# Reordering the launch of a fused encoder layer: x tiles first, modulation chunks summed on VectorE, first row rounded in halves

## The chip, the core and the metric

The kernel is one program on one core of a Trainium2 chip. The metric is the device time of one execution in microseconds (us), as the median of the runs. An execution's time is a little longer than the span in its profile, which counts from the first to the last instruction.

## What is computed

The layer takes x (1024 tokens by 1024 channels) and one conditioning vector c:

```python
c_act = silu(c)
sh_m, sc_m, g_m, sh_f, sc_f, g_f = split(c_act @ w_ada + b_ada, 6)
u = layer_norm(x) * (1 + sc_m) + sh_m
z = u @ w_in                  # pooling, attention, convolution and gate inputs
...                           # three mixer branches, merged by sigmoid gates, @ w_o
x = layer_norm(ALPHA * x + g_m * mix_out, ln_mix_g, ln_mix_b)
u = layer_norm(x) * (1 + sc_f) + sh_f
h = square(relu(u @ w_ff1 + b_ff1))
x = layer_norm(ALPHA * x + g_f * (h @ w_ff2 + b_ff2), ln_ff_g, ln_ff_b)
```

All is float32. The change concerns the first four lines: the shift sh_m and the scale sc_m (2 x 1024 numbers), the normalised and transposed x, and the first columns of z. A matrix product of float32 numbers is made of three products of rounded parts: each operand is cut into a high part (rounded to the type fp32r) and a low part (the rest), and hi x hi, hi x lo and lo x hi are added up in PSUM.

## The kernel before

Each engine runs one list of instructions written out by hand, and the lists are tied by semaphores; an instruction that waits holds up all that stands behind it on its engine. SP issues nearly all loads, on one queue, in the order in which they are written (lines 518 to 549).

The launch has these pieces.

**The x tiles.** x comes as eight tiles of 128 tokens (512 KB each). For each tile VectorE (DVE) takes the statistics (`stats`, L1392 to L1395), ScalarE (ACT) takes a root (L950), DVE makes the scale and bias (`scale_bias`, L1400 and L1401), ACT normalises (L955), TensorE (PE) transposes in eight pieces of 128x128 (`transpose_x`, L2127) and ACT copies the result from PSUM to `x_t` (`save_tile`). The last tile is normalised and copied by DVE instead (L1420, L1486). `x_t` holds x by channel: eight rows of 128 channels by 1024 tokens, called activation rows here.

**The modulation.** The columns of w_ada come in twelve chunks of 512 columns (2 MB each), the first four in two halves. Chunks 0 and 1 hold the shift, 2 and 3 the scale; the first half of the modulation columns (activation rows 0 to 3) needs chunks 0 and 2, the second half chunks 1 and 3. Chunks 0 and 2 are multiplied on PE with c_act as the stationary operand (`row_chunk`, L2083), which gives a row of 512 numbers; ACT copies it to SBUF (`save_ada_row`), and four products of one column turn it into columns (`row_columns`, L2097). Chunks 1 and 3 are summed by DVE, eight multiply-adds of 128x512 each, into an accumulator (`add_rows`, L1434 and L1445), and PE sums over the partitions (L2099). DVE adds the bias columns (`mixer_columns`, L1471 and L1473). The bias columns are transposed by PE from `rows_a` and copied into `cols` by DVE (L1416, L1417).

**Modulated rows.** For each activation row k ACT computes x_t * scale + shift into one of two buffers `u_tmp` (L988), the high part is rounded out of it (`act_hi`, on ACT, L934, or for row 0 on DVE, L1478), and DVE takes the low part as a difference (`cut_u_lo`, L1481, into `act_lo`, which lies over `x_t`).

**Weight blocks.** The columns of w_in come in blocks of 128 columns (512 KB each). ACT rounds a block (`cut_hi`), DVE takes its low part (`cut_lo`, L1386). Blocks 0 and 1 have a raw buffer each; block 2 has its own high and low parts but uses block 0's raw buffer again, so that its load waits for block 0's low part.

**First products.** Blocks 0, 1 and 2 are multiplied with the activation rows as these come (`rows_part`): per block and row six products of 512 tokens, three for each half of the tokens (`product`, L2063 to L2065). Rows 0 to 3 of the three blocks come first, then PE's sums of chunks 1 and 3, then rows 4 to 7. From block 3 on a block is multiplied with all eight rows in one go.

The later chunks (4 to 11), the later blocks and everything else follow behind that. Far behind, the biases of the second layer norm and of the MLP are loaded under two semaphores, `ln_in` and `ff2b_in`.

```python
            pe.wait_ge(w_lo_done, 1)
            for k in range(2):
                rows_part(0, k)
            ...
            for k in range(4):
                rows_part(2, k)
            row_columns(1)
            row_columns(3)
            for k in range(4, 6):
                for n in (1, 0, 2):
                    rows_part(n, k)
```

## Time and profile before

| | us |
|---|---|
| median of 3 runs | 1424.09 |
| lowest and highest run | 1423.28, 1426.13 |
| profiled execution | 1423.2 |
| its span | 1421.4 |
| PE busy in the span | 1393.2 |
| DVE busy | 968.6 |
| ACT busy | 645.6 |

The span is one execution taken by the hardware profiler. Busy time counts what an engine's instructions took; a matmul's end is modelled, so that consecutive matmuls overlap in the listing and their spacing is the difference of their starts. PEclk is the share of TensorE's full clock that was granted in a stretch. "Idle before <- X" names what ended an engine's idle time. A few matmul records can be missing from a trace.

### The profile page before, as it was taken

The numbers are of one execution on the slowest core, as the hardware profiler recorded it, in microseconds if no ns is written. First come the engines' busy times: TensorE is split into PE (matmuls) and PEld (weight loads), VectorE is DVE, ScalarE is ACT, GpSimd is POOL, SyncE is SP. The second block draws the span as 40 slices with busy tenths as digits, with TensorE's granted clock in tenths as the row PEclk, the third lists the DMA queues.
The fourth block names the chain that finished last, engine by engine and source line by source line (L and its number), as shares of the span: only waits on it lengthen the run. The fifth ranks groups of instructions, "written<-read, shape, count | busy, mean of one in ns | idle before, by whom it ended". The sixth has DMA issues, their size and how long they took to land.

```text
span 1421.4 us, 17299 instructions
## 1 busy us (share of the span) xinstructions
PE 1393.2 (98%) x6522; PEld 1149.8 (81%) x6522; DVE 968.6 (68%) x1340; ACT 645.6 (45%) x914; POOL 418.3 (29%) x453
## 2 busy tenths in 40 slices
PE   7799999999999999999999999999999999999996
PEld 3688888888888888888888888888888888888885
DVE  4788677776479936464768797556566736437787
ACT  5512587787641124101617764443345535343251
POOL 1006355556655000000024326443444200001315
PEclk9899999999999999999999999999999999999998
DMA  9775465665474222763622555444445968456361
GB/s 349 264 255 172 144 184 166 186 179 156 151 243 156 96 97 90 238 193 93 220 84 89 196 174 193 148 139 143 158 160 210 313 263 292 165 214 237 118 223 60
DMA packets 159083, 256.42 MB, mean 180 GB/s; under 512 B 11352, under 2 KB 81422, under 8 KB 159000
## 3 DMA queue, kind: packets, MB, share of 16 engines
q1 hardware_dynamic: 144152, 204.97, 43.1%
q0 software_dynamic: 14848, 50.34, 10.6%
q8 instruction: 52, 0.85, 0.3%
q14 instruction: 31, 0.25, 0.1%
HBM read 182.36 MB, written 68.71 MB: 177 GB/s over the span
## 4 chain that ended last, share of the span: by engine, by line
PE 92%; DVE 4%; DMA 1%; ACT 1%; issue 1%; SPq 1%; DVEq 0%; ACTq 0%
PE ps L2063 24%; PE ps L2065 24%; PE ps L2064 24%; PE ps L2212 12%; PE ps L2252 2%; PE ps L2277 2%; PE ps L2262 2%; DVE part_lo L1920 1%; DMA mid<-in_x_dram 1%; PE ps L2402 0%; DVE q L1981 0%; DMA k_raw<-tw_scratch 0%; DVE bn L1392 0%; ACT part_hi L934 0%; PE ps L2127 0%
## 5 line engine op out<-in xcount | busy, mean ns | idle before, releaser
L2063 PE MATMUL ps<-act_hi,w_hi 128*128 128x512 f32 (+1 forms) x480 | 187.8, 391 | 8.9 <-DVE act_lo L1481 8.9
L1920 DVE TENSOR_TENSOR part_lo<-k_raw,part_hi 128x1024 fp32r<-128x1024 f32 x112 | 148.2, 1352 | 56.2 <-ACT part_hi L934 53.0
L2064 PE MATMUL ps<-act_lo,w_hi 128*128 128x512 f32 (+1 forms) x480 | 185.2, 386 | 0.0
L2065 PE MATMUL ps<-act_hi,w_lo 128*128 128x512 f32 (+1 forms) x480 | 185.1, 386 | 0.0
L2063 PE MATMUL ps<-part_hi 128*128 128x512 f32 x448 | 174.3, 389 | 0.0
L2064 PE MATMUL ps<-part_lo,part_hi 128*128 128x512 f32 x448 | 174.3, 389 | 0.0
L2065 PE MATMUL ps<-part_hi,part_lo 128*128 128x512 f32 x448 | 174.3, 389 | 0.0
L934 ACT ACTIVATE part_hi<-k_raw 128x1024 fp32r<-128x1024 f32 x112 | 116.4, 1059 | 111.4 <-DMA k_raw<-tw_scratch 49.4
L2063 PEld LDWEIGHTS ps<-act_hi,w_hi 128*128 128x128 f32 x480 | 91.4, 190 | 27.8 <-issue 5.9
L1386 DVE TENSOR_TENSOR w_lo<-w_raw,w_hi 128x1024 fp32r<-128x1024 f32 x51 | 64.5, 1266 | 67.0 <-ACT w_hi L934 67.0
L2064 PEld LDWEIGHTS ps<-act_lo,w_hi 128*128 128x128 f32 x480 | 91.5, 191 | 18.6 <-issue 1.0
L2065 PEld LDWEIGHTS ps<-act_hi,w_lo 128*128 128x128 f32 x480 | 91.3, 190 | 18.0
L2212 PE MATMUL ps<-act_hi,w_lo 128*128 128x512 f32 x240 | 99.8, 416 | 0.0
L1310 ACT ACTIVATE h_buf<-h_buf,cols 128x1024 f32<-128x1024 f32 x28 | 32.3, 1152 | 145.6 <-DVE h_buf L1915 145.6
L2064 PEld LDWEIGHTS ps<-part_lo,part_hi 128*128 128x128 f32 x448 | 84.1, 188 | 17.5
L2063 PEld LDWEIGHTS ps<-part_hi 128*128 128x128 f32 x448 | 84.1, 188 | 17.5
L2065 PEld LDWEIGHTS ps<-part_hi,part_lo 128*128 128x128 f32 x448 | 84.1, 188 | 17.3
L2212 PE MATMUL ps<-act_hi,w_hi 128*128 128x512 f32 x240 | 95.2, 397 | 0.1
L2212 PE MATMUL ps<-act_lo,w_hi 128*128 128x512 f32 x240 | 94.3, 393 | 0.0
L934 ACT ACTIVATE w_hi<-w_raw 128x1024 fp32r<-128x1024 f32 x52 | 54.7, 1052 | 85.1 <-PE ps L2065 85.0
L893 POOL TENSOR_TENSOR resid<-resid,q 128x512 f32<-128x512 f32 x16 | 25.2, 1609 | 218.8 <-DVE q L1981 218.8
L2063 PE MATMUL ps<-act_hi,set_hi 128*128 128x512 f32 x224 | 87.1, 389 | 0.0
(260 smaller groups left out, 3196.9 us busy)
## 6 DMA issues: line engine op xcount, KB each, us to landing
k_raw<-h_scratch SPq DMA_DIRECT2D x112, 256.0 KB, 4.5
w_raw<-in_w_in_dram SPq DMA_DIRECT2D x42, 512.0 KB, 4.3
ada<-in_w_ada_dram SPq DMA_DIRECT2D x8, 2048.0 KB, 9.7
tw_rows<-in_w_ff_dram POOLq DMA_DIRECT2D x64, 256.0 KB, 4.2
tw_scratch<-tw_sum POOLq DMA_DIRECT2D x32, 512.0 KB, 3.4
h_scratch<-h_sum POOLq DMA_DIRECT2D x64, 256.0 KB, 3.3
k_raw<-tw_scratch SPq DMA_DIRECT2D x64, 256.0 KB, 5.4
pair_raw<-in_w_ff_dram SPq DMA_DIRECT2D x13, 1024.0 KB, 6.6
```

What stands on the lines that cost most here:

```text
L893: nc.gpsimd.tensor_tensor(row, row, quad[:, t % 4, :], ALU.add).then_inc(quad_added, 1)
L934: return nc.scalar.activation(out, in_, ACT.Copy, **kw)
L1310: nc.scalar.activation(row, row, ACT.Relu, bias=cols[:, R_FF1 + n:R_FF1 + n + 1]).then_inc(relu_done, 1)
L1386: nc.vector.tensor_tensor(lo[:, :, :], w_raw[n % 2][:, :, :], f(hi[:, :, :]), ALU.subtract)\
L1920: nc.vector.tensor_tensor(part_lo[s][:, :, :], k_raw[rs][:, :, :], f(part_hi[s][:, :, :]), ALU.subtract)\
L2063: nc.tensor.matmul(out, sh, mh, start=first, stop=False)
L2064: nc.tensor.matmul(out, sh, ml, start=False, stop=False)
L2065: return nc.tensor.matmul(out, sl, mh, start=False, stop=last)
L2212: ins = nc.tensor.matmul(ps[:, hz % 2, :], s, v, start=kk == 0, stop=kk == 23)
L2252: ins = nc.tensor.matmul(ps[:, 4 + part, 0:n], qs[s][:, h, t * P:(t + 1) * P], kd[s][:, term, h, ks], start=term == 0, stop=term == 1)
L2262: ins = nc.tensor.transpose(banks(6)[:, cs], probs[b % 2][:, cs], ident[:, :])
L2277: ins = nc.tensor.matmul(ps[:, 2 + b % 2, 0:2 * P], vs[s][:, t + 1 - nb + m, h * P:(h + 1) * P], pt[:, b % 2, m, :, :], start=m == 0, stop ...
```

## The change

- **Order of loads.** SP issues all eight x tiles first, then the small biases, then the halves of chunk 0 and of chunk 2, weight blocks 0 and 1, chunk 1, block 2 and chunk 3. Block 2 gets a raw buffer of its own (`third_raw`), and its load waits for the sixth transposed tile only.
- **Tiles.** Statistics and scales go tile by tile rather than in pairs. ACT normalises and copies all eight tiles.
- **Chunks.** Chunk 2 and the first half of chunk 0 are summed on DVE, each chunk into an accumulator of its own (`total`, `add_row`); the late half of chunk 0 still goes through PE as a row. Chunks 1 and 3 have accumulators of their own too, and their multiply-adds are interleaved. The biases are not added by DVE: PE transposes them straight into the accumulation group of the columns (`bias_columns`), and the sums add to them, so that DVE only copies the shift and adds 1 to the scale. The copy of `cols` moves behind the low part of row 1.
- **First rows.** For rows 0 and 4 ACT rounds x_t * scale + shift straight into `act_hi` in two halves of 512 tokens (`round_x`), while DVE computes the same into `u_tmp` (`modulate_first`) for the low part. ACT rounds the other rows as before.
- **Products.** PE takes the products with the high part of a row (which need no low part) for the blocks first and those with the low part behind them (`high_part`, `low_part`), for each row. The sum of chunk 1 moves ahead of block 2's row 3.
- **Fillers.** PE transposes the identity matrix into a free bank four times ahead of the sums of chunks 0 and 2, and eight times behind them (`keep_active`).
- **Far behind**, `ff2b_in` is merged into `ln_in`, with the counts raised.

```diff
+FIRST_CHUNKS = (0, 2, 1, 3)
...
+    third_raw = at("third_raw", [P, KT, P], f32, 84 * KB)
...
+    total = {0: partial[2], 2: partial[0], 1: at("total1", [P, HALF], f32, X + 74 * KB),
+             3: at("total3", [P, HALF], f32, X + 78 * KB)}
...
             def load_block(n):
-                if n >= 2:
+                if n == 2:
+                    sp.wait_ge(z_done, 6)
+                elif n >= 3:
                     sp.wait_ge(w_lo_done, n - 1)
...
             def load_ada(i):
                 if i == 3:
...
+                    sp.wait_ge(head_ps_done, 3)
+                if 3 <= i < 7:
+                    sp.wait_ge(partial_done, FIRST_CHUNKS.index(i - 3) + 1)
...
             sp.dma_start(c_raw[:, :], c[0].rearrange("(p k) -> p k", k=8)).then_inc(c_in, 16)
-            load_ada_half(0, 0)
-            load_x(range(2))
-            load_ada_half(0, 1)
-            load_x(range(2, 4))
+            load_x(range(ST))
...
-            load_ada_half(2, 0)
-            load_x(range(4, 6))
-            load_ada_half(2, 1)
-            load_x(range(6, ST))
+            load_ada(0)
+            load_ada(2)
             load_block(0)
+            load_block(1)
             load_ada(1)
-            load_block(1)
+            load_block(2)
             load_ada(3)
-            load_block(2)
...
             pool.wait_ge(gate_in, 32)
-            pool.wait_ge(ff2b_in, 16)
+            pool.wait_ge(ln_in, 48)
             nc.gpsimd.tensor_tensor(ff2_bias[:, :], ff2_bias[:, :], gate_ff[:, :], ALU.mult).then_inc(ff2b_scaled, 1)
             pool.wait_ge(ff2b_scaled, 1)
-            pool.wait_ge(ln_in, 32)
...
-            for i in range(0, ST, 2):
+            for i in range(ST):
...
+                if i >= 1:
+                    norm(i - 1, i - 1, mid[:, i - 1, :])
+                if i >= 2:
+                    save_tile(i - 2)
+            act.wait_ge(norm_ready, ST)
+            nc.scalar.activation(mid[:, ST - 1, :], mid[:, ST - 1, :], ACT.Identity, bias=neg_mean[:, ST - 1:ST],
+                                 scale=rstd[:, ST - 1:ST]).then_inc(norm_end, 1)
+            act.wait_ge(head_ps_done, 3)
+            copy(ada_row, ps[0:1, 0, :]).then_inc(head_sb_done, 1)
+            for i in (ST - 2, ST - 1):
+                save_tile(i)
+            cut_hi(0)
+            cut_hi(1)
...
-                if k >= 1:
-                    act.wait_ge(u_step, 2 * k)
-                    copy(act_hi[:, k, :], u_tmp[k % 2][:, :]).then_inc(u_step, 1)
+                act.wait_ge(u_step, 2 * k + 1)
+                copy(act_hi[:, k, :], u_tmp[k % 2][:, :]).then_inc(u_step, 1)
+
+            def round_x(k):
+                for h in range(2):
+                    cs = slice(h * HALF, h * HALF + HALF)
+                    nc.scalar.activation(act_hi[:, k, cs], x_t[:, k, cs], ACT.Identity, bias=mod[:, k:k + 1],
+                                         scale=mod[:, KT + k:KT + k + 1]).then_inc(u_step, 1)
 
             act.wait_ge(mod_done, 1)
             act.wait_ge(x_copied, ST)
-            for k in range(3):
+            round_x(0)
+            for k in range(1, 4):
                 modulate_x(k)
-            cut_hi(1)
-            modulate_x(3)
             cut_hi(2)
             act.wait_ge(mod_done, 2)
-            for k in range(4, KT):
+            round_x(4)
+            for k in range(5, KT):
                 modulate_x(k)
...
+            row_step = {}
+
+            def add_row(i, k):
+
+                if k % 4 == 0:
+                    dve.wait_ge((ada_in, ada_end_in)[k // 4][i % 3], 16 * (i // 3 + 1))
+                out, row, scalar = total[i][:, :], ada[i % 3][:, k, :], c_act[:, k:k + 1]
+                if k == 0:
+                    ins = nc.vector.tensor_scalar(out, row, scalar, None, ALU.mult)
+                else:
+                    dve.wait_ge(dve_step, row_step[i])
+                    ins = nc.vector.scalar_tensor_tensor(out=out, in0=row, scalar=scalar, in1=out,
+                                                         op0=ALU.mult, op1=ALU.add)
+                if k == (3 if i == 0 else 7):
+                    ins.then_inc(partial_done, 1)
+                else:
+                    steps[0] += 1
+                    row_step[i] = steps[0]
+                    ins.then_inc(dve_step, 1)
+
+            for t in range(ST):
+                dve.wait_ge(x_in[t], 16)
+                stats(mid[:, t, :], t)
+                if t >= 1:
+                    scale_bias(t - 1, t - 1)
+            for k in range(4):
+                add_row(0, k)
+            scale_bias(ST - 1, ST - 1)
...
             def mixer_columns(h):
-                dve.wait_ge(cols_done, 1)
                 dve.wait_ge(reduced, 2 * h + 2)
...
+                shift, scale = slice(4 * h, 4 * h + 4), slice(KT + 4 * h, KT + 4 * h + 4)
+                nc.vector.tensor_copy(mod[:, shift], ps[:, 6 + h, shift])
+                nc.vector.tensor_scalar_add(mod[:, scale], ps[:, 6 + h, scale], 1.0).then_inc(mod_done, 1)
+
+            def modulate_first(k):
+                dve.wait_ge(x_copied, ST)
+                dve.wait_ge(mod_done, k // 4 + 1)
+                link(nc.vector.tensor_scalar(u_tmp[0][:, :], x_t[:, k, :], mod[:, KT + k:KT + k + 1], mod[:, k:k + 1],
+                                             ALU.mult, ALU.add))
...
+            for k in range(KT):
+                add_row(2, k)
+            cut_lo(0)
             mixer_columns(0)
-            dve.wait_ge(z_done, ST)
-            nc.vector.tensor_copy(x_t[:, :, (ST - 1) * P:ST * P], tile_banks(ST - 1)).then_inc(x_copied, 1)
-            cut_lo(0)
+            modulate_first(0)
+            cut_lo(1)
             cut_u_lo(0)
             cut_u_lo(1)
-            cut_lo(1)
+            dve.wait_ge(head_ps_done, 2)
+            nc.vector.tensor_copy(cols[:, 0:ROWS_A], ps[:, 7, PIECE:PIECE + ROWS_A])
+            nc.vector.tensor_copy(cols[:, ROWS_A:ROWS_A + ROWS_C], ps[:, 7, PIECE + P:PIECE + P + ROWS_C])\
+                .then_inc(cols_done, 1)
+            for k in range(4):
+                add_row(1, k)
             cut_u_lo(2)
-            start_chunk(1)
             cut_u_lo(3)
-            end_chunk(1)
             cut_lo(2)
-            ada_chunk(3)
+            for k in range(4):
+                add_row(1, k + 4)
+                add_row(3, k)
+            for k in range(4, KT):
+                add_row(3, k)
             mixer_columns(1)
+            modulate_first(4)
...
+            def bias_columns(h):
+                nc.tensor.matmul(ps[:, 6 + h, 0:16], rows_a[R_ADA:R_ADA + 16, :], ident[0:16, 0:16],
+                                 start=True, stop=False)
+
+            def sum_columns(i):
+
+                pe.wait_ge(partial_done, FIRST_CHUNKS.index(i) + 1)
                 for m in range(4):
                     out, ms = ps[:, 6 + i % 2, 4 * i + m:4 * i + m + 1], slice(m * P, (m + 1) * P)
-                    if i in (0, 2):
-                        ins = nc.tensor.matmul(out, ada_row[i][:, ms], ones_row[0:1, 0:1], start=True, stop=True)
-                    else:
-                        ins = nc.tensor.matmul(out, partial_of(i)[:, ms], ones_row[:, 0:1], start=True, stop=True)
+                    ins = nc.tensor.matmul(out, total[i][:, ms], ones_row[:, 0:1], start=False, stop=i >= 2 and m == 3)
...
-            pe.wait_ge(head_sb_done, 2)
-            row_chunk(0, 0)
-            transpose_x(0)
-            transpose_x(1)
-            row_chunk(0, 1).then_inc(head_ps_done, 1)
-            transpose_x(2)
-            transpose_x(3)
+            for i in range(5):
+                transpose_x(i)
             pe.wait_ge(small_in, SMALL_ROWS)
...
-            row_columns(0)
+            bias_columns(0)
             transpose_x(5)
-            row_chunk(2, 1).then_inc(head_ps_done, 1)
+            pe.wait_ge(head_sb_done, 2)
+            pe.wait_ge(ada_end_in[0], 16)
+            for k in range(4, 8):
+                ins = nc.tensor.matmul(ps[0:1, 0, :], c_act[:, k:k + 1], ada[0][:, k, :], start=k == 4, stop=k == 7)
+            ins.then_inc(head_ps_done, 1)
             transpose_x(6)
-            row_columns(2)
             transpose_x(7)
 
-            def rows_part(n, k):
+            def keep_active(n):
+                for m in range(n):
+                    nc.tensor.transpose(ps[:, 0, m % 4 * P:(m % 4 + 1) * P], ident[:, :], ident[:, :])
+
+            pe.wait_ge(head_sb_done, 3)
+            for m in range(4):
+                nc.tensor.matmul(ps[:, 6, m:m + 1], ada_row[:, m * P:(m + 1) * P], ones_row[0:1, 0:1],
+                                 start=False, stop=False)
+            keep_active(4)
+            sum_columns(0)
+            sum_columns(2)
+            keep_active(8)
+
+            def high_part(n, k):
+                hi, lo = w_part(n, k)
+                for h in range(2):
+                    if k % 4 == 0:
+                        pe.wait_ge(u_step, 2 * k + 1 + h)
+                    else:
+                        pe.wait_ge(u_step, 2 * k + 2)
+                    out, part = ps[:, P1_BANKS[n] + h, :], act_hi[:, k, half_cols(h)]
+                    nc.tensor.matmul(out, hi, part, start=k == 0, stop=False)
+                    nc.tensor.matmul(out, lo, part, start=False, stop=False)
+
+            def low_part(n, k):
                 pe.wait_ge(u_lo_done, k + 1)
                 for h in range(2):
...
-                                  k == 0, k == KT - 1)
+                    ins = nc.tensor.matmul(ps[:, P1_BANKS[n] + h, :], w_part(n, k)[0], act_lo[:, k, half_cols(h)],
+                                           start=False, stop=k == KT - 1)
                 if k == KT - 1:
                     ins.then_inc(z_done, 1)
...
+            for k in range(4):
+                for part in (high_part, low_part):
+                    for n in range(2):
+                        if k == 0:
+                            pe.wait_ge(w_lo_done, n + 1)
+                        part(n, k)
             pe.wait_ge(w_lo_done, 3)
             for k in range(4):
-                rows_part(2, k)
-            row_columns(1)
-            row_columns(3)
+                high_part(2, k)
+                low_part(2, k)
+                if k == 2:
+                    pe.wait_ge(cols_done, 1)
+                    bias_columns(1)
+                    sum_columns(1)
+            sum_columns(3)
             for k in range(4, 6):
-                for n in (1, 0, 2):
-                    rows_part(n, k)
+                for part in (high_part, low_part):
+                    for n in (1, 0, 2):
+                        part(n, k)
             for n in (1, 0, 2):
                 for k in range(6, KT):
-                    rows_part(n, k)
+                    high_part(n, k)
+                    low_part(n, k)
```

## Rows read from the trace of the kernel before

**Rows 1.** The page's first part, whole span: busy time, share, instructions of each engine.
```profile
PE 1393.2 (98%) x6522; PEld 1149.8 (81%) x6522; DVE 968.6 (68%) x1340; ACT 645.6 (45%) x914; POOL 418.3 (29%) x453
```

**Rows 2.** Waits of PE, whole span: total us, times, longest us.
```profile
PE ps L2063 <- DVE act_lo L1481: 8.9, 2, 4.7
```

**Rows 3.** Stages: us, busy (records) of PE, PEld, DVE, ACT, POOL; PEclk; DMA; GB/s.
```profile
31.45:34.88 3.43, 3.02 (x24) 2.60 (x24) 0.71 (x3) 2.44 (x3) 0.00 (x0) 1.00 1.11 340
34.88:38.30 3.42, 0.00 (x0) 0.00 (x0) 3.14 (x4) 2.44 (x3) 0.00 (x0) 1.00 1.05 385
39.21:45.06 5.85, 5.85 (x14) 4.59 (x15) 3.79 (x4) 5.79 (x7) 0.00 (x0) 0.50 0.79 266
58.70:60.54 1.84, 1.83 (x17) 1.75 (x15) 0.25 (x1) 0.00 (x0) 0.00 (x0) 1.00 1.03 301
60.54:64.69 4.15, 0.00 (x0) 0.00 (x1) 1.62 (x4) 3.58 (x4) 0.00 (x0) 0.70 1.06 375
64.69:69.01 4.32, 4.32 (x10) 3.45 (x11) 4.18 (x6) 3.42 (x4) 0.00 (x0) 0.50 1.05 393
83.30:117.50 34.20, 34.20 (x149) 27.66 (x148) 33.17 (x41) 4.06 (x4) 8.52 (x8) 1.00 0.79 265
```

**Rows 4.** PE's timeline, 0 to 84: start, duration, line, operation, count, [idle before].
```profile
6.78 5.67 PE L2083 MATMUL ps<-ada,c_act 128*1 128x512 f32 x8 [6.78 <-DMA ada<-in_w_ada_dram]
...
27.85 3.59 PE L2083 MATMUL ps<-ada,c_act 128*1 128x512 f32 x8
31.38 1.09 PE L2127 MATMUL ps<-ident,mid 128*128 128x128 f32 x8
32.40 1.05 PE L2097 MATMUL ps<-ones_row,h_pad 1*128 1x1 f32 x8
...
58.70 1.84 PE L2099 MATMUL ps<-ones_row,partial 128*128 128x1 f32 x16
64.69 0.80 PE L2063 MATMUL ps<-act_hi,w_hi 128*128 128x512 f32 x1 [4.16 <-DVE act_lo L1481]
...
83.17 0.39 PE L2063 MATMUL ps<-act_hi,w_hi 128*128 128x512 f32 x1
```

**Rows 5.** DVE's timeline, 0 to 40.
```profile
8.17 1.29 DVE L1392 BATCH_NORM_STATS2 bn<-mid 128x6 f32<-128x512 f32 x2 [5.24 <-DMA mid<-in_x_dram]
...
9.80 1.28 DVE L1392 BATCH_NORM_STATS2 bn<-mid 128x6 f32<-128x512 f32 x2
...
25.17 1.29 DVE L1392 BATCH_NORM_STATS2 bn<-mid 128x6 f32<-128x512 f32 x2 [0.99 <-DMA mid<-in_x_dram]
...
33.76 0.17 DVE L1473 TENSOR_SCALAR mod<-mod 128x4 f32<-128x4 f32 x1
```

**Rows 6.** Groups by shape, DVE, 0 to 83.4: count, busy us, mean ns, idle before.
```profile
L1445 DVE SCALAR_TENSOR_TENSOR partial<-ada,c_act,partial 128x512 f32<-128x512 f32 x24 | 18.0, 751 | 0.8
...
L1481 DVE TENSOR_TENSOR act_lo<-u_tmp,act_hi 128x1024 fp32r<-128x1024 f32 x8 | 9.7, 1224 | 4.0 <-ACT act_hi L934 3.9
...
L1420 DVE TENSOR_SCALAR mid<-mid,rstd,neg_mean 128x1024 f32<-128x1024 f32 x1 | 0.8, 812 | 0.0
...
L1416 DVE COPY cols<-ps 128x112 f32<-128x112 f32 x1 | 0.3, 271 | 0.0
```

**Rows 7.** Groups by shape, ACT, 0 to 83.4.
```profile
L988 ACT ACTIVATE u_tmp<-x_t,mod 128x1024 f32<-128x1024 f32 x8 | 9.8, 1232 | 18.2 <-DVE mod L1473 15.4 <-DVE x_t L1486 1.9 <-DVE act_lo L1481 0.9
L955 ACT ACTIVATE mid<-mid,neg_mean,rstd 128x1024 f32<-128x1024 f32 x7 | 8.4, 1235 | 0.5 <-DVE neg_mean L1401 0.3
L934 ACT ACTIVATE act_hi<-u_tmp 128x1024 fp32r<-128x1024 f32 x7 | 7.4, 1058 | 0.2
L934 ACT ACTIVATE x_t<-ps 128x1024 f32<-128x1024 f32 x7 | 7.0, 1019 | 1.2 <-PE ps L2127 1.0
...
L950 ACT ACTIVATE rstd<-rstd 128x1 f32<-128x1 f32 x8 | 1.5, 200 | 8.9 <-DVE rstd L1395 8.9
...
L934 ACT ACTIVATE h_pad<-ps 1x512 f32<-1x512 f32 x2 | 1.2, 580 | 0.7 <-PE ps L2083 0.7
```

More of the change, by code:

```diff
@@ L124, in trunk_layer @@
     h_pad = at("h_pad", [P, 2, PAD + SEQ], f32, X + 84 * KB)
-    ada_row = [h_pad[0:1, i // 2, PAD + i % 2 * HALF:PAD + (i % 2 + 1) * HALF] for i in range(4)]
+    ada_row = h_pad[0:1, 0, PAD:PAD + HALF]
     z_pool = mid[:, 0:2, :]
@@ L368, in arrived @@
         def arrived(n):
-            return sum(48 if is_branch(m) else 16 for m in range(n % 2, n + 1, 2))
+            return sum(48 if is_branch(m) else 16 for m in range(n % 2, n + 1, 2) if m != 2)
         def quad_bank(i, t):
@@ L944, in cut_hi @@
                     act.wait_ge(*block_used(n - 2))
[L945 removed]
+                copy(w_parts(n)[0][:, :, :], raw_part(n)[:, :, :]).then_inc(w_hi_done, 1)
             def take_root(count, t):
```

120 lines of the change are left out of this document (22 added, 98 removed).

## The prediction

> **What bounds the kernel now.** I read the page first, then the waits, then the launch by stages and by engine. TensorE (PE) is busy for 98% of the span [rows 1]. Its products wait for another engine in only two places, 8.9 us together, the longer 4.7 [rows 2]; so the other is 4.2. In time order these are the first product of the launch at 39.2 and the fifth activation row at 64.69 [rows 3, 4]. Behind that PE works without a wait to its end, so whatever PE reaches earlier at the end of the launch is carried to the end of the kernel. I measure everything at one point: the first product of the fourth weight block, at 83.17 [rows 4].
>
> Between 39.2 and 83.17 PE has two phases, each of 72 products (3 blocks x 4 rows x 6). The first can start when the first half of the modulation columns is written, a moment that I call M: 33.76 + 0.17 = 33.9 before [rows 5]. The second starts after VectorE (DVE) has summed chunks 1 and 3 and the second half is written. Both restarts ran at a granted clock of 0.50, the lower of its two levels (1.2 of 2.4 GHz): 14 products in 5.85 us and 10 in 4.32, that is 0.42 to 0.43 each [rows 3]. In the second phase the remaining 62 took 83.17 - 69.01 = 14.16, 0.228 each. So phase two cost 83.17 - 64.69 = 18.48, against 72 x 0.228 = 16.4 at the full clock.
>
> **Start of the launch.** SP's queue now carries all eight x tiles first. In the old order x6 landed at 25.17 and x0 at 8.17, with six tiles of 0.52 MB, three half chunks of 1.05 and the small loads between, 6.4 MB: 375 GB/s [rows 5]. At that rate an x tile takes 1.40 us and half an ada chunk 2.80. x0 loses the half chunk ahead of it: 8.17 - 2.80 = 5.4; x7 lands at 15.2, chunk 0 at 18.0 and 20.8, chunk 2 at 23.6 and 26.4, weight blocks 0 and 1 at 27.8 and 29.2, chunk 1 at 32.0 and 34.8, block 2 (own buffer, no wait for block 0's) at 36.2, chunk 3 at 39.0 and 41.8.
>
> DVE: one tile's statistics take 9.80 - 8.17 = 1.63 [rows 5], scale and bias two one-column operations of 0.17, say 0.35. First tile done at 7.0, second 8.7, then 1.98 each: eighth at 20.5. Then tile 6's scale and the four rows of chunk 0, 4 x 0.75 [rows 6], end at 23.9; tile 7's scale, queued behind them, at 24.2. ScalarE (ACT) spends per tile a root of 0.20, a norm of 1.24 and a copy of 1.02 [rows 7], 2.45, and is the slower one: from 9.0 its norms start every 2.45, that of tile 5 ends near 22.0, that of tile 7 at 26.8 (DVE's 24.2 is hidden).
>
> PE: transpose of tile 5 (1.09, [rows 4]) to about 23.6 with some slack for a low clock; then the late half of chunk 0 as a row. Such a half took 3.59, and 5.67 when it was the first work of PE [rows 4]; twice 3.59 is the worst. It ends at 27.2, 29.3 or 30.8; I take 28.3. Then transposes 6 and 7 (2.2), four one-column products (1.05), four filler transposes (0.55), the sums of chunks 0 and 2 (1.84, [rows 4]; chunk 2's eight rows on DVE ended at 24.2 + 6.0 = 30.2): 33.9, and two small DVE operations, 0.4: M = 34.3, between 33.2 and 36.8. Beside it run the copy of tile 7 on ACT (to 31.5), the rounding of weight block 0 (1.06) and its low part on DVE (1.22), which stands ahead of the columns there: 33.8, level with PE. So tiles that land 11 us earlier leave M where it was: the time moves from the tiles to the chunks, and from this part alone I expect nothing.
>
> **From M to phase two.** Before, PE's first product came at M + 5.3, behind a tile copy, a modulation, a rounding and a low part. Now ACT rounds half of row 0 straight from x_t: half of 1.23, or the 0.58 of a 512-column row [rows 7], taken as 0.65 with its wait: PE starts at M + 0.75. The eight filler transposes (1.1) lie in that gap.
>
> But phase two hangs on DVE, in order: modulation 0.81 (M + 0.85), low part of block 1 (1.22 like each low part; 2.1), low part of row 0 (3.3), of row 1 (ACT is ready at 1.35 + 1.23 + 1.06 = 3.65, so 4.9), the two column copies (0.27 and less [rows 6]; 5.4), four rows of chunk 1 (8.4), low parts of rows 2 and 3 (10.8; ACT was ready at 8.3), of block 2 (12.0), eight rows of chunks 1 and 3 (18.0), four rows of chunk 3 (21.0). PE adds the sum of chunk 3 (0.92), DVE the columns (0.4), ACT half a row (0.65): the second phase starts at M + 23.0 = 57.3, not at 64.69. Old: M + 30.8. The difference is the shorter entry (the old one was 1.24 + 1.06 + 1.22 of three operations in series, the new 0.65), half the sums behind the last chunk, and DVE's copy, rounding and idle time gone.
>
> PE's own work of phase one is hidden: starting at M + 0.75 and waiting for row 2's low part (M + 9.6) it is through near M + 19.7 at the full clock, 2.3 before the last sum. A low clock at the start (14 products, +2.8) is caught up while it waits for DVE, so at that place I price it at 0, at most 0.5.
>
> Phase two: 72 x 0.228 = 16.4 plus 0.4 for the half rows that still come one by one; end at 57.3 + 16.8 = 74.1, against 83.17: **9.1 gained**. If the clock is low for the first ten products again, 2.0 less. DVE in phase two: row 4's low part is out at M + 24.8; then four rows of chunk 4 stand ahead of row 5's. Chunk 4 is asked for when chunk 1's sum ends (M + 17.2) and takes 5.6 plus at most the 4 us that lay before the first data at 375 GB/s (8.17 - 4.2): at the latest M + 26.8, 2.0 after DVE wants it; PE has about 1.3 in hand there, so 0 to 0.7.
>
> Behind 83.17, DVE is busy for 33.17 of 34.20 us [rows 3] without PE ever waiting. Its work there is released by PE's own blocks (the end of block 1 lets ACT round block 3); block 3's low part then stands behind chunk 4's last four rows about 0.5 later relative to PE than before, and PE reaches it 3 us later still: 0. The merged count for the late biases costs 0: the bias was already behind the two norm rows on SP's queue, and both waiting engines needed it next. POOL has nothing in the launch.
>
> **The clock.** In 31.45 to 34.88 PE ran only transposes and one-column products and was still granted 1.00; through 34.88 to 38.30 it did nothing and was granted 1.00, and it then started at 0.50. Behind the one-column sums of 58.70 to 60.54 it idled 4.15 us, with a mean of 0.70, and again started at 0.50 [rows 3]. The new wait ahead of phase two holds about 1.0 idle, 0.92 of sums and 1.05 idle, shorter than either idle stretch, so I take the full clock there with a doubt: minus 0.2 in the mean. The Trainium skill, "TensorE: Matmul & The Clock Gate", Part 4: PE-mode transpose, has it that transposes don't count as busy for the full clock; by that the launch's transposes and the fillers would warm nothing, and rival 1's time would come out. The trace agrees only in part with that page: no row shows transposes raising the clock, and one shows it not falling under them.
>
> **Sum.** 9.1 - 0.2 = 8.9 off the profiled execution's 1423.2, whose span is 1421.4: 1414.3. The median of the runs, 1424.09, is 0.9 above that execution, so 1415.2.
>
> **Rivals.**
> 1. Late and low (transposes count for nothing): the row half ends at 30.8 (M = 36.8, 2.5 later) and phase two starts at the low clock (-2.0). For it: both restarts before were low, and nothing but transposes precedes the row half. Against: over four idle us preceded each, and here the whole row half, dense products, lies ahead. Gain 9.1 - 4.5 = 4.6: 1423.2 + 0.9 - 4.6 = 1419.5.
> 2. No gain: the chunks, now behind the tiles, come so late that M slips by 9 us. Chunk 2 would have to land 9 to 12 us after 26.4, at about half of 375 GB/s. No stretch of [rows 3] is under 266. 1424.
> 3. Slower: the split into high and low parts makes PE wait at each part, and the clock stays low through phase one. 72 x 0.43 = 31 us, plus sums: phase two at M + 34.8 instead of M + 23.0; the end at M + 51.6 = 85.9, 2.7 behind before: 1426.8, and more if phase two stays low too. A microsecond at the low clock costs 0.47; 2.3 are free, so it decides from (9.1 + 2.3) / 0.47 = 24 us at the low clock. Against: at that clock PE is slower than the rows come and has no waits, as in 39.21 to 45.06, behind which the clock rose.
>
> **How the numbers follow.** Forecast 0.58, rival 1 0.30, rival 2 0.06, rival 3 0.06. The forecast's own reach: M at 33.2 and rows on DVE that overlap (up to 0.8) give 1413; M at 35.5 with part of a low start 1417. With rival 1, 1412.3 to 1419.5 leaves out 2 in 10. A change under 0.2% (2.8 us) can't be told from none here; so faster 0.88, same 0.06, slower 0.06.
>
> **What would show it.** Right: last x tile by 16; columns' first write within 33 to 37; first product 0.6 to 1.0 later; phase two at 56 to 60, behind DVE's rows of chunk 3 rather than behind PE; fourth block's first product at 73 to 77; no new PE wait after it. Wrong: M beyond 38, a granted clock of 0.5 for over 10 us, a PE wait for row 5's low part of over 1, or a wait of PE after the launch that eats the gain.

## The result: 1411.3 us, further down than forecast

The changed kernel takes 1411.33 us in the median of four runs (1410.6 to 1411.8), before 1423.68 beside it: ratio 0.9909 [0.9894, 0.9924]. Five more runs, on another occasion, gave 1412.94 (1410.7 to 1414.04) against 1423.58: 0.9921 [0.9908, 0.9933]. The forecast was 1415.2, the low end of its range 1412.3: all of the first four runs lie under that range, the median of the five later ones just inside it. The profiled execution took 1411.56, its span is 1409.8: 11.6 us less than the span of before, against 8.9 forecast.

**The profile after.** The page's first part; what answers to it is [rows 1]. PE's busy time fell by 8.4; three of the four row halves, 3.59 or more each, went to DVE, whose own busy time grew by 7.4:
```profile
PE 1384.8 (98%) x6522; PEld 1152.3 (82%) x6522; DVE 976.0 (69%) x1351; ACT 646.1 (46%) x916; POOL 419.8 (30%) x453
```
PE's waits in the first 140 us (total, times, longest): of the two waits of [rows 2] the one ahead of the first product is gone, and the one ahead of phase two is 1.2. The first line is the wait for tiles in the launch, the second the wait ahead of phase two, and the third, of 0.3, lies behind the launch and is new.
```profile
PE ps L2131 <- ACT mid L951: 12.2, 4, 10.1
PE ps L2172 <- ACT act_hi L988: 1.2, 1, 1.2
PE ps L2239 <- DVE kd L1586: 0.3, 1, 0.3
```
PE's timeline, which answers to [rows 4]:
```profile
18.67 1.68 PE L2131 MATMUL ps<-ident,mid 128*128 128x128 f32 x8 [0.17 <-ACT mid L951]
...
20.90 1.09 PE L2131 MATMUL ps<-ident,mid 128*128 128x128 f32 x8
21.92 3.59 PE L2146 MATMUL ps<-ada,c_act 128*1 128x512 f32 x8
25.44 1.97 PE L2131 MATMUL ps<-ident,mid 128*128 128x128 f32 x16
27.34 1.05 PE L2157 MATMUL ps<-ones_row,h_pad 1*128 1x1 f32 x8
28.32 0.66 PE L2153 MATMUL ps<-ident 128*128 128x128 f32 x4
28.81 2.35 PE L2103 MATMUL ps<-ones_row,partial 128*128 128x1 f32 x16
31.02 1.95 PE L2153 MATMUL ps<-ident 128*128 128x128 f32 x8
32.62 0.78 PE L2172 MATMUL ps<-act_hi,w_hi 128*128 128x512 f32 x1
...
52.53 0.95 PE L2103 MATMUL ps<-ones_row,total 128*128 128x1 f32 x8
54.65 0.50 PE L2172 MATMUL ps<-act_hi,w_hi 128*128 128x512 f32 x1 [1.17 <-ACT act_hi L988]
...
71.36 0.39 PE L2078 MATMUL ps<-act_hi,w_hi 128*128 128x512 f32 x1
```
From tile 5's transpose at 20.90 to the sums PE goes from one thing to the next without a wait. Stages (as [rows 3]):
```profile
16.54:18.67 2.13, 1.97 (x8) 1.56 (x8) 2.03 (x7) 2.13 (x4) 0.00 (x0) 0.50 1.05 388
18.67:21.92 3.25, 3.25 (x21) 2.83 (x21) 3.08 (x9) 3.25 (x6) 0.00 (x0) 0.81 1.05 386
21.92:25.44 3.52, 3.52 (x9) 0.58 (x8) 2.91 (x7) 3.04 (x3) 0.00 (x0) 1.00 1.07 373
31.02:32.62 1.60, 1.60 (x9) 1.60 (x10) 1.28 (x4) 1.16 (x2) 0.00 (x0) 0.50 1.03 379
32.62:36.50 3.88, 3.88 (x11) 3.11 (x10) 3.39 (x4) 3.82 (x5) 0.00 (x0) 0.50 1.10 344
36.50:52.53 16.03, 16.03 (x75) 13.09 (x74) 14.37 (x21) 4.08 (x4) 0.00 (x0) 0.98 0.70 252
54.65:71.36 16.71, 16.71 (x72) 13.54 (x73) 14.11 (x19) 10.73 (x10) 0.00 (x0) 1.00 1.03 358
```
The row half (21.92) and the whole of phase two had the full clock, the start of phase one the lower one. DVE's timeline, against [rows 5]: the tiles' statistics, the landing of chunk 2, block 0's low part, the columns (M is the end of the last but one row, 31.43) and the last rows of chunk 3. DVE's own chain, with block 0's low part at its end (29.55 + 1.22), was through only 0.42 ahead of PE's sums, so a faster PE alone would have brought M no more than that:
```profile
5.11 1.29 DVE L1389 BATCH_NORM_STATS2 bn<-mid 128x6 f32<-128x512 f32 x2 [2.32 <-DMA mid<-in_x_dram]
...
23.57 0.49 DVE L1413 TENSOR_SCALAR partial<-ada,c_act 128x512 f32<-128x512 f32 x1 [0.46 <-DMA ada<-in_w_ada_dram]
...
29.55 1.22 DVE L1383 TENSOR_TENSOR w_lo<-w_raw,w_hi 128x1024 fp32r<-128x1024 f32 x1
...
31.20 0.16 DVE L1475 COPY mod<-ps 128x4 f32<-128x4 f32 x1 [0.42 <-PE ps L2103]
31.28 0.15 DVE L1476 TENSOR_SCALAR mod<-ps 128x4 f32<-128x4 f32 x1
...
43.91 7.27 DVE L1416 SCALAR_TENSOR_TENSOR total<-ada,c_act,total 128x512 f32<-128x512 f32 x10
```
ACT's timeline in the tiles, one turn and the start of the next, against [rows 7]:
```profile
17.29 0.20 ACT L946 ACTIVATE rstd<-rstd 128x1 f32<-128x1 f32 x1
17.38 1.24 ACT L951 ACTIVATE mid<-mid,neg_mean,rstd 128x1024 f32<-128x1024 f32 x1
18.54 1.02 ACT L928 ACTIVATE x_t<-ps 128x1024 f32<-128x1024 f32 x1
19.46 0.19 ACT L946 ACTIVATE rstd<-rstd 128x1 f32<-128x1 f32 x1
19.56 1.23 ACT L951 ACTIVATE mid<-mid,neg_mean,rstd 128x1024 f32<-128x1024 f32 x1
```
Each of the three operations lasts what [rows 7] say, but each starts some 0.1 before the listed end of the one ahead of it. From norm to norm it is 19.56 - 17.38 = 2.18, and 2.13 and 2.12 in the two turns ahead of it; from the first norm (8.75) to tile 5's (19.56) the five turns took 10.81, 2.16 each in the mean.

### The profile page after: what moved, and what is told of

The parts are those of the page before. It is cut to its first block, busy times and chain, and to the rows that moved or that the text cites. A ratio compares the mean times of both kernels' runs of the same rounds, so it can differ in the third digit from the quotient of the medians.

```text
span 1409.8 us, 17315 instructions
## 1 busy us (share of the span) xinstructions
PE 1384.8 (98%) x6522; PEld 1152.3 (82%) x6522; DVE 976.0 (69%) x1351; ACT 646.1 (46%) x916; POOL 419.8 (30%) x453
## 4 chain that ended last, share of the span: by engine, by line
PE 96%; DVE 2%; ACT 1%; issue 0%; DMA 0%; DVEq 0%; SPq 0%; ACTq 0%
PE ps L2078 25%; PE ps L2080 25%; PE ps L2079 25%; PE ps L2239 11%; PE ps L2279 2%; PE ps L2304 2%; PE ps L2289 2%; PE ps L2172 1%; PE ps L2173 1%; PE ps L2178 1%; PE ps L2429 1%; PE ps L2131 0%; ACT mid L951 0%; DVE partial L1452 0%; PE ps L2103 0%
## 5 line engine op out<-in xcount | busy, mean ns | idle before, releaser
L2078 PE MATMUL ps<-act_hi,w_hi 128*128 128x512 f32 (+1 forms) x448 | 172.8, 386 | 0.0
L2080 PE MATMUL ps<-act_hi,w_lo 128*128 128x512 f32 (+1 forms) x448 | 170.9, 382 | 0.0
L2079 PE MATMUL ps<-act_lo,w_hi 128*128 128x512 f32 (+1 forms) x448 | 170.9, 382 | 0.0
L2079 PEld LDWEIGHTS ps<-part_lo,part_hi 128*128 128x128 f32 x448 | 84.1, 188 | 17.6
L2078 PEld LDWEIGHTS ps<-act_hi,w_hi 128*128 128x128 f32 x448 | 84.2, 188 | 16.9 <-issue 0.7
L2079 PEld LDWEIGHTS ps<-act_lo,w_hi 128*128 128x128 f32 x448 | 84.2, 188 | 16.8 <-issue 1.0
L2080 PEld LDWEIGHTS ps<-act_hi,w_lo 128*128 128x128 f32 x448 | 84.2, 188 | 16.3
```

Source lines behind the costliest of these rows:

```text
L2078: nc.tensor.matmul(out, sh, mh, start=first, stop=False)
L2079: nc.tensor.matmul(out, sh, ml, start=False, stop=False)
L2080: return nc.tensor.matmul(out, sl, mh, start=False, stop=last)
```

## The experiments

My theory after the result: the mechanism was right, and M, the columns, came 2.9 us early, because ACT's turn is 2.13 and not 2.45 and because the row half ran at the full clock. The rivals were that the tiles or chunks landed faster than at 375 GB/s, and that one of the other parts (halves, split, fillers) brought more than I had counted. The positions below (M, the first product of phase two, the first product of the fourth block) are from each kernel's profiled execution, which need not be the median one; the median is from all its runs, the ratio against before in the same session.

| kernel | median (range) | ratio | M | phase two | 4th block |
|---|---|---|---|---|---|
| changed | 1411.33 (1410.6 to 1411.8) | 0.9909 [0.9894, 0.9924] | 31.43 | 54.65 | 71.36 |
| changed, again | 1412.94 (1410.7 to 1414.04) | 0.9921 [0.9908, 0.9933] | 32.41 | 54.50 | 72.67 |
| old loads | 1420.57 (1419.24 to 1422.0) | 0.9975 [0.9965, 0.9985] | 39.35 | 61.86 | 78.57 |
| no halves | 1416.35 (1413.6 to 1417.92) | 0.9946 [0.9931, 0.9961] | 31.14 | 56.86 | 74.91 |
| no split | 1417.42 (1416.59 to 1419.41) | 0.9953 [0.9937, 0.997] | 32.20 | 60.22 | 78.31 |
| no fillers | 1412.91 (1411.43 to 1415.55) | 0.9926 [0.9911, 0.9941] | 32.87 | 55.81 | 72.54 |
| no fillers, again | 1411.66 (1411.42 to 1414.57) | 0.9918 [0.9905, 0.9932] | 31.09 | 54.61 | 72.67 |
| slower ACT | 1414.23 (1412.53 to 1416.14) | 0.9928 [0.9911, 0.9945] | 34.21 | 56.27 | 74.61 |
| no interleave | 1411.77 (1410.97 to 1412.11) | 0.9912 [0.9897, 0.9927] | 30.74 | 53.54 | 71.41 |
| fewer products | 1412.75 (1412.22 to 1413.61) | 0.992 [0.9906, 0.9935] | 32.57 | 55.44 | 73.41 |
| low parts on POOL | 1412.32 (1411.9 to 1413.85) | 0.9919 [0.9904, 0.9933] | 30.99 | 54.05 | 71.66 |
| straight columns | 1414.01 (1411.13 to 1414.82) | 0.9927 [0.9915, 0.994] | 33.69 | 56.49 | 73.86 |
| straight, copies on ACT | 1413.34 (1411.68 to 1414.93) | 0.9927 [0.9915, 0.994] | 34.04 | 55.78 | 73.30 |

**Old loads.** SP's order of before in the new launch, everything else as changed:
```diff
-            load_x(range(ST))
+            load_ada_half(0, 0)
+            load_x(range(2))
+            load_ada_half(0, 1)
+            load_x(range(2, 4))
...
```


> The changed kernel with SP's old order of loads (half of chunk 0, x0, x1, half of chunk 0, x2, x3, small biases, half of chunk 2, x4, x5, half of chunk 2, x6, x7); all else as changed. Theory (the tiles' landing paces the new launch, since VectorE takes all statistics ahead of its first chunk rows): tile 7 lands near 26.6, its statistics end at 28.2, the four rows of chunk 0 at 31.6 and the eight of chunk 2 near 38, so the columns are written at about 39 instead of 31.4 and the fourth block starts near 79 instead of 71.36: about 1419. Rival (the load order only moves the time from the tiles to the chunks, as the forecast had it): columns near 34, fourth block near 74, 1414.

The seventh tile then lands at 25.1 and the columns are written at 39.35, near the theory's 39; DVE's timeline of this kernel:
```profile
25.10 1.29 DVE L1394 BATCH_NORM_STATS2 bn<-mid 128x6 f32<-128x512 f32 x2 [1.41 <-DMA mid<-in_x_dram]
...
39.20 0.15 DVE L1481 TENSOR_SCALAR mod<-ps 128x4 f32<-128x4 f32 x1
```
So in the new launch, where DVE sums a chunk and a half behind the tiles, the order of loads is worth some 8 us; the forecast had taken it and the summing on DVE together and found them even.

**No halves.** Rows 0 and 4 go by `u_tmp` on ACT like the others:
```diff
-            round_x(0)
-            for k in range(1, 4):
+            for k in range(4):
...
-            modulate_first(0)
```


> The changed kernel with rows 0 and 4 made as the other rows: u_tmp whole on ScalarE, then the rounded part from it; VectorE makes no u_tmp. Theory: an entry takes 1.23 + 1.06 instead of 0.82, 1.5 more at either phase; at phase two all of it shows, at phase one most of it (TensorE was 1.35 behind VectorE at the last sum): fourth block at 73.4 to 74.2, 1413.5 to 1414.2. Rival (hidden at phase one by VectorE's chain): fourth block at 72.9, 1412.8.

The first product came 2.5 behind M instead of 1.2, phase two 25.7 behind M instead of 23.2, a bit over the theory; and the clock fell again at phase two's start (mean 0.62 from 56.86 to 61.30), which the theory had not.

**No split.** The six products of a block and row in the old order:
```diff
-                for part in (high_part, low_part):
-                    for n in range(2):
-                        part(n, k)
+                for n in range(2):
+                    whole_part(n, k)
```


> The changed kernel with the six products of a block and row taken together, behind the row's low part, as before; halves, sums, fillers and order of loads as changed. Theory: the first product waits for row 0's low part (34.7 instead of 32.6, +1.8 to 2.0) and in phase two for row 4's (56.6 instead of 54.65, +2.0); fourth block at 75 to 75.4, about 1415. Rival (the clock gains what the waits cost, since products then run without a break): under +1, 1412.

It cost more than expected: the fourth block at 78.31, not 75 to 75.4. PE's waits of this kernel:
```profile
PE ps L2078 <- DVE act_lo L1486: 6.0, 2, 3.2
```
Behind the longer one, 3.2, phase two also met the low clock: from its sixth product on, eight lay 0.40 to 0.43 apart. The split takes these waits from 6.0 to 1.2.

**No fillers,** and the same once more beside the changed kernel:
```diff
-            keep_active(4)
...
-            keep_active(8)
```


> The changed kernel without the filler transposes (4 ahead of the sums, 8 behind). Theory: they don't hold the clock (it was granted at 0.50 from 30.16 on, among the sums, in spite of them), they cost 0.4 ahead of the columns and 0.4 ahead of the first product: fourth block 0.4 to 0.8 earlier, 1410.6 to 1411. Rival (they shorten the low stretch or keep phase two's clock up): first products low for some 3 us longer, fourth block 0.7 to 2 later, 1412 to 1413.3.

> The changed kernel without the twelve filler transposes, once more. Theory: its 1412.9 of the first time came from the low clock that its row half met ahead of the place where fillers stand, not from their lack; the four ahead of the sums cost TensorE 0.6, of which VectorE's low part of block 0 ahead of the columns lets at most 0.3 through. So 0 to 0.4 under the changed kernel beside it. Rival: the fillers hold the clock and are worth 1.5; then it is 1.0 to 1.6 over it.

The first time its median was above the changed kernel's first four runs, the second time 1.3 below the changed kernel beside it, both inside the 1410.6 to 1414.04 of that kernel's nine runs. No effect of the fillers shows beyond this spread. In the first run the row half took 4.28 and the lower clock lay ahead of the place where fillers stand; in the second it took 3.59 and M was 31.09. The clock was at 0.50 when phase one began without fillers (twice), and also with them in the first profile of the changed kernel; with the eight fillers behind the sums it was at 0.50 there in five of eleven profiles. Two profiles are too few to tell the two apart.

**Slower ACT.** Three more one-column operations on ACT for each tile:
```diff
+                for m in range(3):
+                    nc.scalar.activation(bn_end[:, i // 2, 6 * (i % 2) + m:6 * (i % 2) + m + 1], c_raw[:, m:m + 1],
+                                         ACT.Identity)
```


> The changed kernel with three more one-column operations on ScalarE for each tile (their results are used nowhere). My theory: ScalarE's turn of 2.13 us per tile (root, norm, copy) sets when tile 5 is transposed, and TensorE works back to back from there to the write of the columns; the columns were written early because I had put that turn at 2.45. Each added operation takes 0.1 to 0.2, so the turn becomes 2.4 to 2.7, tile 5's transpose (20.9 before this edit) starts at 22.5 to 24.3, and the columns (31.4), phase two (54.65) and the fourth block's first product (71.4) come later by as much, 1.6 to 3.4; time 1413.0 to 1414.8. Rival: the tiles' landing and VectorE's statistics set it (1.89 a tile): transposes and columns move by less than 0.5, time as the changed kernel, 1411.3.

ACT's turn in this kernel, from norm to norm 20.52 - 18.11 = 2.41, and what PE made of it:
```profile
18.11 1.23 ACT L951 ACTIVATE mid<-mid,neg_mean,rstd 128x1024 f32<-128x1024 f32 x1
19.24 1.01 ACT L928 ACTIVATE x_t<-ps 128x1024 f32<-128x1024 f32 x1
20.15 0.38 ACT L968 ACTIVATE bn_end<-c_raw 128x1 f32<-128x1 f32 x3
20.42 0.20 ACT L946 ACTIVATE rstd<-rstd 128x1 f32<-128x1 f32 x1
20.52 1.23 ACT L951 ACTIVATE mid<-mid,neg_mean,rstd 128x1024 f32<-128x1024 f32 x1
```
```profile
22.30 1.97 PE L2134 MATMUL ps<-ident,mid 128*128 128x128 f32 x8
24.20 4.60 PE L2149 MATMUL ps<-ada,c_act 128*1 128x512 f32 x8
```
With a turn near the 2.45 that I had assumed, and a row half of 4.60 where I had taken 4.7, the columns came at 34.21: the forecast said 34.3. That the two agree so closely is in part luck: tile 5 was transposed at 24.20 and the row half ended at 28.73, 0.6 and 0.4 behind the forecast, and the work behind them was 0.5 shorter. Tile 5's transpose started 1.4 later (five turns of 0.28 more), a little under the theory's 1.6. M moved by 2.8, but TensorE was slower here too: 1.97 against 1.09 for the transpose, 4.60 against 3.59 for the row half. The clock there is read from these durations, since the listing gives 1.00 up to the first change that it holds. Against the three launches whose row half was low as well (M 32.20 to 32.57, below), M is 1.6 to 2.0 later. The rival (tiles or DVE set it) falls: DVE's statistics kept their pace of 1.89, and the transpose moved all the same.

**No interleave.** Chunk 1's last rows, then chunk 3:
```diff
-            for k in range(4):
-                add_row(1, k + 4)
-                add_row(3, k)
-            for k in range(4, KT):
+            for k in range(4, KT):
+                add_row(1, k)
+            for k in range(KT):
                 add_row(3, k)
```


> The changed kernel with chunk 1's last four rows before all eight rows of chunk 3 on VectorE, not interleaved. Theory: interleaved rows cost 0.66 each and rows in series 0.75, so VectorE's last row comes about 0.7 later (eight rows); TensorE is 1.35 behind VectorE at the end of phase one, so phase two starts (54.65) no later: change 0 to 0.2, time 1411.3 to 1411.6; the sum of chunk 1 comes earlier and costs nothing. Rival, as I had forecast it: VectorE sets phase two, so phase two and the end come 0.7 to 0.9 later, time 1412.0 to 1412.2.

The time is the same, but not for the theory's reason. In this run phase one started at the full clock, PE was not behind, and it waited for DVE:
```profile
51.32 1.05 PE L2102 MATMUL ps<-ones_row,total 128*128 128x1 f32 x8 [0.48 <-DVE total L1416]
```
Phase two came at M + 22.8; the changed kernel, when it too started phase one at the full clock (its second profile), had M + 22.1. So beside a full clock the interleaving is worth 0.7, as the rival had it, though this rests on one profile of each; it is covered only where PE starts low. The time came out the same because M was 0.7 earlier than in the first profile, and that is not the edit's doing.

**Fewer products.** PE leaves out the products of block 2 with the low parts of rows 0 to 3:
```diff
                 high_part(2, k)
-                low_part(2, k)
                 if k == 2:
```


> The changed kernel without the products of block 2 with the low parts of rows 0 to 3 (eight products of 0.228, 1.8 us, left out on TensorE only; the low parts are still made). Theory: TensorE, not VectorE, ends phase one, because its low clock at the start (12 products at 0.43) was not caught up; so VectorE becomes the bound after 1.35 and phase two starts 1.2 to 1.4 earlier, at 53.3 to 53.5, the fourth block's first product at 70.0 to 70.2, time 1410.0 to 1410.2 (unless the longer wait lowers the clock). Rival, as forecast: TensorE's phase one is hidden behind VectorE, phase two starts at 54.65 as before, time 1411.3.

The theory is not borne out: phase two came at M + 22.9, 0.8 later than the changed kernel with a full-clock start. That start was at the full clock here too, PE had nothing to catch up, and it only waited longer for DVE:
```profile
52.40 1.87 PE L2103 MATMUL ps<-ones_row,total 128*128 128x1 f32 x8 [1.55 <-DVE total L1416]
```
Behind the wait the clock was at 0.50, and the sums took 1.87 instead of 0.95. In this profile less work on PE went with a longer wait and a low clock; that the wait brought the low clock is not shown.

**Low parts on POOL,** an attempt at a faster version: those of blocks 0 and 2 on GpSimd, the columns' order and the sum of chunk 3 as the expectation says (of block 2's products, two stand behind that sum, not four):
```diff
+            for n in (0, 2):
+                pool.wait_ge(w_hi_done, n + 1)
...
+                nc.gpsimd.tensor_tensor(lo[:, :, :], raw_part(n)[:, :, :], f(hi[:, :, :]), ALU.subtract)\
+                    .then_inc(w_lo_done, 1)
```


> The changed kernel with the low parts of weight blocks 0 and 2 on GpSimd (2.4 us each by its operations of 128x1024 later in the kernel) instead of VectorE (1.22 each), the columns ahead of them on VectorE, without the four fillers ahead of the sums, and the sum of chunk 3 ahead of block 2's last four products. Theory: VectorE sheds 2.4 and TensorE 0.6 ahead of the columns: columns written at 30.8 instead of 31.4, chunk 3's last row at 49.4 instead of 51.2; TensorE's phase one ends at 51.9 instead of 52.5 and its sum of chunk 3 and the columns lie beside its last products, so phase two starts at 52.7 to 53.0 instead of 54.65 with no low clock: fourth block's first product at 69.5, 1.9 earlier, time 1409.4. Rival: GpSimd's operation slows VectorE's beside it or is late itself (over 4 us), so that TensorE waits for a low part: no gain or a loss, 1411.3 to 1414.

The rival came true. POOL's operation on block 2, and the row of chunk 1 on DVE beside it:
```profile
40.48 3.15 POOL L806 TENSOR_TENSOR third_lo<-third_raw,third_hi 128x1024 fp32r<-128x1024 f32 x1 [8.57 <-ACT third_hi L935]
```
```profile
41.29 2.89 DVE L1423 SCALAR_TENSOR_TENSOR total<-ada,c_act,total 128x512 f32<-128x512 f32 x1
```
That row takes 0.75 alone; it ended 0.55 after POOL did. The 2.1 lost there is more than the 1.22 that left DVE. POOL's operation on block 0 (29.54 to 31.90) also stretched the modulation beside it (31.10), from 0.81 to 1.35. The Trainium skill, "SBUF — State Buffer", section "SBUF: two separate sides", says that a DVE operation with two SBUF inputs and a GpSimd operation that reads SBUF take one shared port pair in turns, the later one blocked for the whole instruction; the two rows above agree with it.

**Straight columns,** two more attempts, and the changed kernel again beside them: the late half of chunk 0 with the chunk as the stationary operand, and with that the bias copies moved to ACT and two low products behind chunk 3's sum:
```diff
-                ins = nc.tensor.matmul(ps[0:1, 0, :], c_act[:, k:k + 1], ada[0][:, k, :], start=k == 4, stop=k == 7)
+                for m in range(4):
+                    ins = nc.tensor.matmul(ps[:, 6, m:m + 1], ada[0][:, k, m * P:(m + 1) * P], c_act[:, k:k + 1],
+                                           start=False, stop=False)
```


> The changed kernel once more, as the measure for the three others beside it. Theory: what the runs of one kernel differ in is TensorE's granted clock ahead of the columns; columns written between 30.7 and 32.6, as in the three kernels that have the same launch up to there, phase two 22.8 to 23.2 later, time 1411 to 1412.5. Rival (the first profile was typical of all): columns at 31.4 again, time 1411.3.

> The changed kernel with the late half of chunk 0 multiplied straight into the columns (sixteen products with the chunk's rows as the stationary operand and c_act as one moving column) instead of as a row that ScalarE copies and four products turn. By the sums (1.84 for eight such products) the sixteen take 3.7 at the full clock, the row half took 3.59 to 4.60; the four column products (1.05) and ScalarE's copy (0.59) go. Theory: VectorE's chunk 2, block 0's low part and the columns (ended 30.7 to 31.4) are level with TensorE there, so the columns come 0.2 to 0.5 earlier and the time is 0 to 0.5 under the changed kernel beside it. Rival: TensorE alone sets the columns, 0.9 earlier, time 0.9 under it; or the one-column products take far more than 3.7 (over 5), and it is slower.

> As the kernel with the late half straight into the columns, and the two copies of the bias columns on ScalarE behind row 1 instead of on VectorE (0.27 and 0.21), and block 2's low parts of rows 2 and 3 moved so that two products lie ahead of the sum of chunk 3 and two behind it, in the wait for the second columns. Theory: VectorE's chain loses 0.4 and phase two starts 0.4 earlier; whether TensorE's clock falls at its start or at the start of phase one is 1.4 to 1.7 either way; time 0.3 to 0.9 under the changed kernel beside it. Rival: ScalarE's rows come later by its 0.4 and pace VectorE's low parts, no gain.

Neither is faster than the changed kernel beside them, and their M is later than in any other launch with the new loads but the slowed one. The changed kernel's own expectation held for M (32.41); its time was 0.4 over, and phase two came 22.1 behind M, sooner than expected. PE's timeline and two stages of the first:
```profile
21.72 4.13 PE L2145 MATMUL ps<-c_act,ada 128*128 128x1 f32 x32
```
```profile
23.70:25.70 2.00, 2.00 (x15) 2.00 (x16) 1.89 (x4) 1.21 (x2) 0.00 (x0) 0.74 1.11 339
25.70:29.20 3.50, 3.50 (x18) 3.50 (x19) 3.29 (x5) 1.02 (x1) 0.00 (x0) 0.50 1.15 312
```
The products cost little more than the 3.7 planned, but the clock fell under them, and transposes 6 and 7 took 3.65 instead of 1.97. In the second the clock fell earlier, and they took 5.26, as the rival had it (over 5):
```profile
21.91 5.26 PE L2146 MATMUL ps<-c_act,ada 128*128 128x1 f32 x32
```
There M waited not for PE but for block 0's low part on DVE (32.68 to 33.91), held up by ACT's rounding behind the late copies of the last tiles. Under the row half (products of 512 columns) no profile shows a fall. The changed kernel's second profile had the lower clock at tile 5's transpose and into the row half:
```profile
20.75 1.96 PE L2131 MATMUL ps<-ident,mid 128*128 128x128 f32 x8 [0.42 <-ACT mid L951]
22.64 4.36 PE L2146 MATMUL ps<-ada,c_act 128*1 128x512 f32 x8
```
Six profiles have the launch of the changed kernel unaltered up to M. In three the row half took 3.59 or 3.60 (M 30.74 to 31.43), in three 4.32 to 4.60 (M 32.20 to 32.57). All six lie under 33.2, the forecast's low end for M. M is only a part of what two runs of a kernel differ in. The fourth block came 1.3 later in the changed kernel's second profile than in its first, and the span was 2.5 longer; the rest lies behind the launch, where PE waited longer in the second (waits of the whole span; the first has 0.3 for kd and none for w_lo):
```profile
PE ps L2078 <- DVE w_lo L1383: 0.7, 1, 0.7
PE ps L2239 <- DVE kd L1586: 0.5, 1, 0.5
```

## Why the prediction was wrong

| step | forecast | first profile | second |
|---|---|---|---|
| x0 landed | 5.4 | 5.11 | |
| chunk 2's first half landed | 23.6 | 23.57 | |
| tile 5 transposed | 23.6 | 21.92 | 22.64 |
| row half ended | 28.3 | 25.44 | 26.93 |
| M | 34.3 | 31.43 | 32.41 |
| phase two | M + 23.0 | M + 23.2 | M + 22.1 |
| phase two lasts | 16.8 | 16.71 | 18.17 |

**The step that failed** is M, and in it two terms: "ScalarE (ACT) spends per tile a root of 0.20, a norm of 1.24 and a copy of 1.02 [rows 7], 2.45, and is the slower one", and "I take 28.3" for the row half's end. Adding three durations of a listing missed that operations in a row overlap there by 0.1 each: a turn was 2.16 in the mean. Tile 5 was transposed 1.7 early in the first profile and 1.0 in the second. Of the 1.7, about 1.0 is the turns, 0.2 the first norm (8.75, not 9.0), and 0.5 the slack for a low clock that was not needed; the forecast's own turns would have ended tile 5's norm at 9.0 + 5 x 2.45 + 1.24 = 22.5, not near 22.0, so that slip hid 0.5 of the error. The row half (3.52 to 4.3 against 4.7) gave the other 1.2 in the first profile, 0.4 in the second. From the row half's end to M it took the 6.0 that was forecast (31.43 - 25.44). The slower ACT, with a turn of 2.41 and a row half of 4.60, comes back to the forecast's M. That the clock would be full there I had doubted: the Trainium skill, "TensorE: Matmul & The Clock Gate", Part 4: PE-mode transpose, has it that transposes don't count as busy. The trace differs: the granted clock was 0.50 to 18.67 and 0.81 in the mean from there to 21.92, so it rose to 1.00 at about 19.9. Up to then PE had done nothing but transposes, and eight of them took 1.97 before and 1.09 after. So rival 1's first half was never near: its M was 36.8. Its second half, a low clock at the start of phase two, came in eight of the thirteen profiles with the new launch, the second of the changed kernel among them; I had priced it at 0.2.

**Landing** was right within 0.3 where M hangs on it, and the rival of faster transfers falls with it. The rival that a part had brought more than I counted falls too: from M to the fourth block it took 71.36 - 31.43 = 39.9, forecast 74.1 - 34.3 = 39.8. **From M to phase two** came out near the number, but by two errors that cancel. DVE was quicker than summed (interleaved rows are 0.66 apart, its last row ended at M + 19.75 and not M + 21.0): with phase one at the full clock phase two comes at M + 22.1. And "at that place I price it at 0, at most 0.5" was wrong for the low clock at the start: in the first profile 12 products at 0.43 left PE 1.35 behind DVE (the sum of chunk 3 at 52.53, DVE's last row at 51.18), and the cover of 2.3 was not there. **Phase two** at the full clock was right, and its low start costs 0.9 to 1.6 (17.6 to 18.3 against 16.71) rather than 2.0. The stage at that start in the changed kernel's second profile:
```profile
55.00:57.90 2.90, 2.90 (x7) 2.15 (x7) 1.23 (x1) 2.87 (x4) 0.00 (x0) 0.50 1.06 333
```
The wait for chunk 4 (0 to 0.7) was right: PE lost nothing to it in the first profile, and 0.3 and 0.5 with the straight columns. In twelve of the thirteen profiles one of the two starts, or both, was low; the thirteenth, the second of the straight columns, was low ahead of M. With a full start of phase one PE is level with DVE or waits for it, and phase two was then low in five of six profiles. So in these profiles a low start of phase one (M + 23.2 against M + 22.1) cost about what a full clock at phase two saved. That this is why fillers, interleaving and fewer products left the time where it was is likely, not shown.

**Behind the launch** the first profile gave back almost nothing: from the fourth block's first product to the end of the span it is 1338.4, before 1421.4 - 83.17 = 1338.2. The second gave back 1.4 (1339.6); over the thirteen profiles it is 1337.7 to 1340.1, and no experiment here says why. What decides at which of its starts the clock falls stays open; only the second of the straight columns held it through both, and its M was 34.04.

## What to carry to other kernels

Take the pace of an engine from the distance of starts of the same operation in a turn, not from a sum of listed durations; here each of five turns was 0.3 shorter than that sum. Where two engines are level, work taken off one becomes a wait on it (1.55 with fewer products, and the clock was low behind it); look for what both lose. A part that is moved to an idle engine must be priced with what it does to its neighbours: for block 2 GpSimd took 1.22 off VectorE and cost it 2.1.

## What was not expected of the hardware

- ACT operations in a row start 0.08 to 0.11 before the listed end of the one ahead; a one-column operation between two others costs 0.09 or 0.10 (three of them 0.28), not its listed 0.20.
- The granted clock rose from 0.50 to 1.00 while PE had run transposes alone (at about 19.9), and it fell from 1.00 to 0.50 under one-column products with PE busy throughout (between 23.7 and 25.7 in the straight columns).
- A GpSimd operation of 128x1024 stretched a VectorE operation with two inputs from 0.75 to 2.89, and took 3.15 itself, where the one on block 0 took 2.36; that one stretched an operation with one large input from 0.81 to 1.35.
